# Gated linear attention: state scaling moved to ScalarE, gate product and store to GpSimd, transposes before the output

## The edit

ScalarE makes `sc` and scales `d_ps` into `dm`, each in two activations with a per-partition factor. The mask by `halves` goes from the prompt steps; only the diagonal 64x128 blocks of the state are updated, in four operations. GpSimd multiplies the normalized output by the gate and issues the store; `o1` has two buffers. TensorE transposes the next q and k before the output, and its wait ahead of `o_ps` is for `o1` in place of `ob`. VectorE scales the next q and k before it masks the scores.

```diff
-        o1 = ph.sb("o1", [P, BVW])
+        o1 = ph.sb("o1", [P, 2, BVW])
 # GpSimd
+            def gate(t):
+                n = SAMPLE if is_sample(t) else P
+                pool.wait_ge(o1_ready, t.now)
+                pool.wait_ge(gr_ready, t.now)
+                if number(t) != 0:
+                    pool.wait_ge(o_stored[t.prev.p], t.prev.dma)
+                pool.tensor_tensor(ob[0:n, t.p, :], o1[0:n, t.p, :], gr[0:n, t.p, :], ALU.mult).then_inc(ob_ready, 1)
+                pool.wait_ge(ob_ready, t.now)
+                pool.dma_start(OB[t.t][0:n], ob[0:n, t.p, :]).then_inc(o_stored[t.p], 16)
             def step(t):
                 pool.wait_ge(zb_loaded[t.p], t.dma)
                 pool.wait_ge(ob_ready, t.back2)
                 pool.tensor_tensor(gr[:, t.p, :], zb[:, t.p, CR:CR + BVW],
                                    gout[:, :, :].rearrange("p h v -> p (h v)"), ALU.mult).then_inc(gr_ready, 1)
+                if number(t) != 0:
+                    gate(t.prev)
 # ScalarE
-            def store(t):
-                act.wait_ge(ob_ready, t.now)
-                act.dma_start(OB[t.t][0:n], ob[0:n, t.p, :]).then_inc(o_stored[t.p], 16)
+            def scale_state(t):
+                act.wait_ge(b_exp, t.now)
+                act.wait_ge(st_ready, t.back1)
+                act.wait_ge(o_ready, t.back1)
+                for j in range(NP):
+                    ins = act.activation(sc[:, j, :], st[:, j, :], ACT.Copy, scale=ec[:, t.p, j, 0:1])
+                ins.then_inc(sc_ready, 1)
+            def scale_update(t):
+                act.wait_ge(d_ready, t.now)
+                act.wait_ge(st_ready, t.back1)
+                for j in range(NP):
+                    ins = act.activation(dm[:, j, :], d_ps[:, j * VW:(j + 1) * VW], ACT.Copy, scale=ec[:, t.p, j, 2:3])
+                ins.then_inc(dm_ready, 1)
             def step(t):
+                if not is_sample(t):
+                    scale_state(t)
                 if number(t) != 0:
                     square(t.prev)
                 if not is_sample(t):
                     exps(t.next)
+                    scale_update(t)
                     take_qkT(t.next)
-                if number(t) != 0:
-                    store(t.prev)
 # VectorE, outputs(t, n)
-                dve.tensor_tensor(o1[0:n, :]..., o_ps[t.p][0:n, :]..., across(ors[0:n, :], BV), ALU.mult)
-                dve.drain()
-                dve.wait_ge(gr_ready, t.now)
-                dve.wait_ge(o_stored[t.p], t.dma)
-                dve.tensor_tensor(ob[0:n, t.p, :], o1[0:n, :], gr[0:n, t.p, :], ALU.mult).then_inc(ob_ready, 1)
+                dve.wait_ge(ob_ready, t.back2)
+                dve.tensor_tensor(o1[0:n, t.p, :]..., o_ps[t.p][0:n, :]..., across(ors[0:n, :], BV), ALU.mult
+                                  ).then_inc(o1_ready, 1)
 # VectorE, step(t)
-                dve.tensor_tensor(sc[:, :, :], st[:, :, :], e[:, :, 0:1].to_broadcast([P, NP, VW]), ALU.mult
-                                  ).then_inc(sc_ready, 1)
+                scale_qk(t.next)
                 mask_att(t, P, tri[:, :])
-                scale_qk(t.next)
-                dve.wait_ge(d_ready, t.now)
-                dve.tensor_tensor(dm[:, :, :], d_ps[:, :]..., halves[:, :, :, :]..., ALU.mult)
-                dve.drain()
-                dve.tensor_tensor(dm[:, :, :], dm[:, :, :], e[:, :, 2:3].to_broadcast([P, NP, VW]), ALU.mult)
+                dve.wait_ge(dm_ready, t.now)
+                dve.wait_ge(sc_ready, t.now)
                 for j in range(NP):
-                    if j == 0:
-                        dve.drain()
-                    ins = dve.scalar_tensor_tensor(st[:, j, :], st[:, j, :], e[:, j, 1:2], dm[:, j, :],
-                                                   ALU.mult, ALU.add)
+                    for e in range(2):
+                        k, v = slice(e * BK, (e + 1) * BK), slice(e * BV, (e + 1) * BV)
+                        ins = dve.scalar_tensor_tensor(st[k, j, v], st[k, j, v], ec[k, t.p, j, 1:2], dm[k, j, v],
+                                                       ALU.mult, ALU.add)
                 ins.then_inc(st_ready, 1)
 # TensorE, step(t)
-                pe.wait_ge(st_ready, t.back1)
+                pe.wait_ge(dm_ready, t.back1)
...
                 scores(t, P)
+                turn_qk(t.next)
                 pe.wait_ge(sc_ready, t.now)
                 pe.wait_ge(att_masked, t.now)
-                pe.wait_ge(ob_ready, t.back2)
+                pe.wait_ge(o1_ready, t.back2)
...
                 ins.then_inc(o_ready, 1)
-                turn_qk(t.next)
```

More of the change, by code:

```diff
@@ L887, in gla @@
         zf_loaded, zb_loaded = ph.loads("zf_loaded"), ph.loads("zb_loaded")
-        o_stored = ph.stores("o_stored")
+        o_stored = ph.loads("o_stored")
         s_stored = ph.load("s_stored")
@@ L895, in gla @@
             "st_ready", "o_squared", "o_summed", "gr_ready", "ob_ready"))
+        dm_ready, o1_ready = ph.event("dm_ready"), ph.event("o1_ready")
         q_masked, d8_ready, d8_used = ph.load("q_masked"), ph.load("d8_ready"), ph.load("d8_used")
@@ L990, in step @@
                                    gout[:, :, :].rearrange("p h v -> p (h v)"), ALU.mult).then_inc(gr_ready, 1)
-            all_steps(pool, NT, step)
+                if number(t) != 0:
+                    gate(t.prev)
+            tiles(pool, step)
+            gate(at(pool, NT - 1))
+            for p, n in enumerate(((NT + 1) // 2, NT // 2)):
+                pool.wait_ge(o_stored[p], 16 * n)
         @block.scalar
@@ L1019, in square @@
                 act.activation(osq[0:n, :], o_ps[t.p][0:n, :], ACT.Square).then_inc(o_squared, 1)
-            def store(t):
-                n = SAMPLE if is_sample(t) else P
-                act.wait_ge(ob_ready, t.now)
-                act.dma_start(OB[t.t][0:n], ob[0:n, t.p, :]).then_inc(o_stored[t.p], 16)
+            def scale_state(t):
[11 more added lines that the diff above has]
+                ins.then_inc(dm_ready, 1)
             def step(t):
+                if not is_sample(t):
+                    scale_state(t)
                 if number(t) != 0:
@@ L1038, in _ @@
             square(at(act, NT - 1))
-            store(at(act, NT - 1))
-            for p, n in enumerate(((NT + 1) // 2, NT // 2)):
-                act.wait_ge(o_stored[p], 16 * n + 16)
         @block.vector
@@ L1073, in outputs @@
                 dve.drain()
-                dve.tensor_tensor(o1[0:n, :].rearrange("p (h v) -> p h v", v=BV),
-                                  o_ps[t.p][0:n, :].rearrange("p (h v) -> p h v", v=BV), across(ors[0:n, :], BV), ALU.mult)
-                dve.drain()
-                dve.wait_ge(gr_ready, t.now)
-                dve.wait_ge(o_stored[t.p], t.dma)
-                dve.tensor_tensor(ob[0:n, t.p, :], o1[0:n, :], gr[0:n, t.p, :], ALU.mult).then_inc(ob_ready, 1)
+                dve.wait_ge(ob_ready, t.back2)
+                dve.tensor_tensor(o1[0:n, t.p, :].rearrange("p (h v) -> p h v", v=BV),
+                                  o_ps[t.p][0:n, :].rearrange("p (h v) -> p h v", v=BV), across(ors[0:n, :], BV), ALU.mult
+                                  ).then_inc(o1_ready, 1)
             def step(t):
@@ L1086, in step @@
                     return
-                e = ec[:, t.p, :, :]
-                dve.wait_ge(b_exp, t.now)
-                dve.wait_ge(o_ready, t.back1)
-                dve.tensor_tensor(sc[:, :, :], st[:, :, :], e[:, :, 0:1].to_broadcast([P, NP, VW]), ALU.mult
-                                  ).then_inc(sc_ready, 1)
-                mask_att(t, P, tri[:, :])
-                scale_qk(t.next)
-                dve.wait_ge(d_ready, t.now)
-                dve.tensor_tensor(dm[:, :, :], d_ps[:, :].rearrange("p (j v) -> p j v", j=NP),
-                                  halves[:, :, :, :].rearrange("p j e v -> p j (e v)"), ALU.mult)
-                dve.drain()
-                dve.tensor_tensor(dm[:, :, :], dm[:, :, :], e[:, :, 2:3].to_broadcast([P, NP, VW]), ALU.mult)
+                scale_qk(t.next)
+                mask_att(t, P, tri[:, :])
+                dve.wait_ge(dm_ready, t.now)
+                dve.wait_ge(sc_ready, t.now)
                 for j in range(NP):
-                    if j == 0:
-                        dve.drain()
-                    ins = dve.scalar_tensor_tensor(st[:, j, :], st[:, j, :], e[:, j, 1:2], dm[:, j, :],
-                                                   ALU.mult, ALU.add)
+                    for e in range(2):
+                        k, v = slice(e * BK, (e + 1) * BK), slice(e * BV, (e + 1) * BV)
+                        ins = dve.scalar_tensor_tensor(st[k, j, v], st[k, j, v], ec[k, t.p, j, 1:2], dm[k, j, v],
+                                                       ALU.mult, ALU.add)
                 ins.then_inc(st_ready, 1)
```

## The program it belongs to

```python
def step(state, inp):                      # per chunk of tokens
    qc, kc, vc, gc = inp
    b = jnp.cumsum(gc, axis=2)
    o_inter = jnp.einsum('bhck,bhkv->bhcv', qc * jnp.exp(b), state)
    rel = jnp.where(causal[:, :, None], b[:, :, :, None, :] - b[:, :, None, :, :], -jnp.inf)
    att = jnp.einsum('bhtk,bhsk,bhtsk->bhts', qc, kc, jnp.exp(rel))
    o = o_inter + jnp.einsum('bhts,bhsv->bhtv', att, vc)
    b_last = b[:, :, -1:, :]
    new_state = jnp.exp(b_last[:, :, 0, :])[..., None] * state + jnp.einsum(
        'bhsk,bhsv->bhkv', kc * jnp.exp(b_last - b), vc)
    return new_state, o
# after it, per head: o_b = rmsnorm(o, gla_out_g) * silu(br)
```

## The kernel as it stood

| | |
|---|---|
| median of 3 runs | 10393.97 us (10389.65 to 10396.26) |
| profiled execution, first to last instruction (span) | 10390.8 us |
| busy over the span: TensorE, VectorE, ScalarE, GpSimd | 91%, 68%, 45%, 7% |
| first and last state scaling in `gla` (L1090) | 2278.6 us, 2604.8 us |
| mean granted TensorE clock in 2280 to 2604 us | 0.83 of full |

### Profiler output for the unedited kernel

The page is one execution under the profiler, slowest core; times in us unless marked ns, Lnnn a source line. Parts: engine busy times, 40 slices in busy tenths (PEclk is TensorE's granted clock), DMA queues, the critical chain, the costliest instruction groups (busy, mean ns, idle before and its releaser), DMA issues.

```text
span 10390.8 us, 141444 instructions
## 1 busy us (share of the span) xinstructions
PE 9450.8 (91%) x42008; PEld 6801.5 (65%) x42009; DVE 7043.7 (68%) x11477; ACT 4718.9 (45%) x7253; POOL 751.2 (7%) x624
## 2 busy tenths in 40 slices
PE   6989989976769999958999999999999999999996
PEld 5768868865324555535777777777777777777774
DVE  4445545558425565537888888888888888888885
ACT  1213346641101111112666666666666666666664
POOL 0100000011000000000000000000000000000001
PEclk9999989988779999969999999999999999999998
DMA  7321133333431111111333342333333342423333
GB/s 276 132 83 72 72 116 125 126 111 112 146 123 60 67 63 63 52 38 70 112 110 124 96 135 87 119 101 119 101 119 102 121 144 93 138 84 119 101 119 87
DMA packets 286130, 1101.36 MB, mean 106 GB/s; under 512 B 42899, under 2 KB 53254, under 8 KB 246118
## 3 DMA queue, kind: packets, MB, share of 16 engines
q1 hardware_dynamic: 177606, 756.89, 20.2%
q0 software_dynamic: 54576, 196.54, 8.1%
q10 hardware_dynamic: 53872, 147.02, 3.9%
HBM read 2722.46 MB, written 288.92 MB: 290 GB/s over the span
## 4 chain that ended last, share of the span: by engine, by line
PE 53%; SPq 0%; DMA 0%; issue 0%; DVE 0%; POOLq 0%; DVEq 0%; ACT 0%; POOL 0%; ACTq 0%
PE ex_hps L2807 20%; PE ex_yps L2807 16%; PE ex_hps L2819 15%; PE ex_tps L2795 3%; DMA out<-ex_y,ex_to 0%; SPq L2524 0%; SPq L2518 0%; DMA ex_xg<-x_rows,ex_idx 0%; SPq L2519 0%; DMA ex_gt<-slot_gates 0%; SPq L2541 0%; POOLq L2444 0%; SPq L2551 0%; DVE ex_y L2754 0%; DVE ex_lin L2762 0%
## 5 line engine op out<-in xcount | busy, mean ns | idle before, releaser
L2714 DVE TENSOR_TENSOR ex_w_lo<-ex_w,ex_w_hi 128x1024 fp32r<-128x1024 f32 x1500 | 1753.9, 1219 | 117.3 <-ACT ex_w_hi L2631 91.3
L2631 ACT ACTIVATE ex_w_hi<-ex_w 128x1024 fp32r<-128x1024 f32 x1500 | 1505.5, 1054 | 209.8 <-PE ex_hps L2807 193.9
L2819 PE MATMUL ex_hps<-ex_w,ex_xT 128*128 128x512 f32 x3600 | 1571.1, 593 | 2.2 <-ACT ex_xT_hi L2655 1.6
L2721 DVE TENSOR_TENSOR ex_w_lo<-ex_w,ex_w_hi 128x1024 fp32r<-128x1024 f32 x1192 | 1445.3, 1223 | 131.2 <-ACT ex_w_hi L2639 21.4
L2639 ACT ACTIVATE ex_w_hi<-ex_w 128x1024 fp32r<-128x1024 f32 x1192 | 1266.3, 1062 | 333.9 <-PE ex_hps L2807 277.8
L2819 PEld LDWEIGHTS ex_hps<-ex_w,ex_xT 128*128 128x128 f32 x3600 | 683.6, 190 | 805.1 <-issue 791.7
L2807 PE MATMUL ex_hps<-ex_w_hi,ex_xT_hi 128*128 128x512 f32 x3000 | 938.6, 394 | 0.0
L2807 PE MATMUL ex_hps<-ex_w_lo,ex_xT_hi 128*128 128x512 f32 x3000 | 927.3, 390 | 0.0
L2807 PE MATMUL ex_hps<-ex_w_hi,ex_xT_lo 128*128 128x512 f32 x3000 | 924.3, 389 | 0.0
L2807 PE MATMUL ex_yps<-ex_w_hi,ex_aT_hi 128*128 128x512 f32 x2384 | 747.6, 395 | 0.0
L2679 ACT ACTIVATE ex_hb<-ex_glu 128x1024 f32<-128x1024 f32 x150 | 176.2, 1175 | 1235.6 <-DVE ex_glu L2759 1235.6
(11 more groups left out here) (427 smaller groups left out, 13752.0 us busy)
## 6 DMA issues: line engine op xcount, KB each, us to landing
ex_w<-in_exp_w SPq DMA_DIRECT2D x648, 2048.0 KB
ex_w<-in_exp_w SPq DMA_DIRECT2D x644, 1024.0 KB
ex_b<-in_exp_b SPq DMA_DIRECT2D x162, 1024.0 KB
ex_b<-in_exp_b SPq DMA_DIRECT2D x161, 512.0 KB
dl_qkv<-z_rows SPq DMA_DIRECT2D x96, 512.0 KB
p_x<-in_x_prompt SPq DMA_DIRECT2D x64, 512.0 KB
out<-in_cache_swa_k SPq DMA_DIRECT2D x8, 4080.0 KB
out<-in_cache_swa_v SPq DMA_DIRECT2D x8, 4080.0 KB
```

The source lines that it names most:

```text
L2631: act.activation(w_hi[:, u % RING, :], unit1(u), ACT.Copy).then_inc(u1_hi, 1)
L2714: dve.tensor_tensor(w_lo[:, u % RING, :], unit1(u), w_hi[:, u % RING, :], ALU.subtract).then_inc(u1_lo, 1)
L2721: dve.tensor_tensor(w_lo[:, (U1 + k) % RING, :], w2_sb[:, k, :], w_hi[:, (U1 + k) % RING, :], ALU.subtract).then_inc(u2_lo, 1)
L2819: ins = pe.matmul(h_ps[:, c * 512:(c + 1) * 512], xT[:, k, :], w1_sb[:, k, c * 512:(c + 1) * 512], start=(k == 0), stop=False, skip_group_ ...
```

## Timing with the edit

New time over old: 0.9967, so close to no change.

The changed kernel takes 10358.3 us, the median of 6 runs (10355.96 to 10360.97), against 10394.7 us for the kernel before, beside it on the same chip: a ratio of 0.9967 with a 95% interval of 0.9956 to 0.9979. That is 36 us less, where 64 us had been forecast; the time lies inside the forecast range of 10290 to 10365 us, 7 us from its slow end.

A forecast was written before the change was run, and what follows sets the result against it. VectorE's list was taken to bound the attention step: 3.9 us off, 0.2 and 0.9 to 1.8 back, with a ring as second bound. From 10.5 to 8.5 us a step saves 64 us over 32: 10330 us, range 10290 to 10365.

The forecast's parts named there:

- VectorE's list: Gated-linear-attention stage: VectorE's own work, about 8.5 us plus drains, bounds the step; after the change 7.7 to 8.6 us.
- Four passes off VectorE's list: Attention-stage step: state scaling, two passes over the update and gate product leave VectorE, 3.6 us, 3.9 with drains.
- Four small state updates: VectorE's state update in the attention stage: four small operations taken as 0.2 us dearer than two large ones.
- VectorE's passes held up by GpSimd's two products: Attention-stage step: contention with GpSimd's two products gives VectorE's other passes back an estimated 0.9 to 1.8 us.
- A ring as second bound: Attention-stage chain from output through ScalarE, VectorE's q/k scaling and TensorE's transposes to next output: 7.4 to 8.8 us.

## Afterwards

### Why the prediction was right in direction and half off in size

**The cause of the gain.** VectorE's list set the length of a step, and the two scalings that left it for ScalarE are what made the kernel faster. With only these two put back on VectorE, and the gate product and the order of the work as after the change, the kernel took 10388.4 us against 10394.1 for the kernel before, a ratio whose interval holds 1; with the whole change it took 10358.3 against 10394.7. Moving the two scalings and nothing else was not run. The prediction named VectorE as what bounds the step, and this held.

**What came back, and the shortfall.** The forecast was 8.5 us a step from 10.5, and 64 us in all; the steps went to 9.24 us and the kernel became 36 us faster. Most of what came back is GpSimd's doing: its two products of 1.26 and 1.28 us hold up VectorE. With both of them cut to 8 of 512 columns the step fell to 7.6 us. With both put on VectorE, which then does 1.4 us more work a step, the kernel took 10347.5 us, 11 us less than with the change, and its slowest execution (10351.2) was under the fastest with the change (10356.0). The page of the Trainium skill on SBUF (SBUF — State Buffer, Who interferes with whom) says that a VectorE instruction with two SBUF inputs contends with a GpSimd instruction that reads SBUF, that one with at most one such input does not outside its 2-port modes, and that the port pair which the two engines share is an exclusive lock. The traces agree: a pass over q with both inputs in SBUF took 1.27 us beside a product in place of 0.41, while a pass over 512 columns out of PSUM took its usual 0.68 us wholly inside one. But the forecast already held this loss: 8.5 us is what its list gives with 1.7 us of it (10.5 - 3.9 + 0.2 + 1.7), and 1.6 us were measured. The 0.7 us a step by which it missed lie in two other terms: the passes taken off VectorE with their drains were put 0.4 us too high, and the price of cutting the state update 0.3 us too low.

**The terms, step by step:**

- *Four passes off VectorE's list, 3.6 us, 3.9 with their drains (the state scaling, two passes over the update, the gate product).* In the kernel before they were busy (46.4 + 22.2 + 22.2 + 21.7)/32 = 3.5 us a step; the forecast took the state scaling by its median, 1.57 us, where its mean was 1.45. The drains did not show up as a gain: VectorE's gaps were 1.82 us a step before and after, as it now stands longer ahead of its pass over q (20.3 us in all of such time without a named releaser, where the first pass of the step had 11.9). This term was 0.4 us too large.
- *Four small state updates, taken as 0.2 us dearer than two large ones.* Without contention they cost 44.2 us against 28.2, 0.50 us a step. This term was 0.3 us too small: half the elements are more than eaten up by two more instructions.
- *VectorE's passes held up by GpSimd's two products, 0.9 to 1.8 us.* Measured as the growth of the state update and the pass over q against the run with the products cut to 8 columns, it is 1.05 + 0.56 = 1.6 us a step, inside the estimate. It had been read off the state scaling of the kernel before, 1.57 us by its median and 0.69 at least, and rightly: that pass ended 0.55 us behind the product both there and with the scalings back on VectorE. The loss eats the gate product's gain whole: with that product alone back on VectorE the kernel took 10362.6 us, no different.
- *A ring as second bound, 7.4 to 8.8 us a step: an output releases ScalarE's work, then VectorE scales q and k, TensorE transposes them, and the next output follows.* It wasn't what ended last: with the transposes put back behind the output the kernel took 10360.3 us, no change. With GpSimd's products cut down the step was 7.6 us and VectorE's gaps as long as with the change (1.74 and 1.75 us over 2285 to 2510 us), so the ring was then no longer than about 7.6 us, at a granted clock of 0.90 against 0.86. Its own length was not measured.

With the terms as measured, 10.5 - 3.5 + 0.5 + 1.6 = 9.1 us against 9.24; the 0.1 us left is not assigned. The two terms that were mis-sized erred to the same side. The measured 9.24 us lies outside what the forecast gave VectorE's list (7.7 to 8.6 us) and the ring (up to 8.8); that the time still fell inside the range of 10290 to 10365 us is owed to the width of that range.

**Why cutting the update in four costs.** The four 64x128 updates take 345 ns each and 1.43 us from the first start to the last end, longer than their sum of 1.38; the two 128x256 ones took 482 ns each and 0.88 us end to end, less than their sum of 0.96. So neighbours overlapped before and no longer do. That is about half of the 0.55 us between 0.88 and 1.43: had the three pairs of neighbours overlapped by 0.08 us each, the four would have taken an estimated 1.14 us. The other half is the length itself, as an update with half the columns takes 345 ns and not half of 482. The Trainium skill (VectorE: DVE Perf Modes, Two Vector instructions with no wait between them) gives a model in which an instruction is held until all earlier ones have finished where an input or its output starts in another group of 32 partitions than the last one from the same memory; here starts alternate between partition 0 and 64. The missing overlap agrees with it; another order of the four, both upper blocks and then both lower ones, was not tried.

### What to carry to other kernels

When VectorE bounds a loop, moving a pass to ScalarE takes it off the list, whereas a product moved to GpSimd can come back as waiting: price it by its whole GpSimd duration wherever the VectorE passes beside it read two SBUF operands. Here 1.6 us of the 2.5 us that the two products lasted came back, but a single pass lost 1.60 us to a product of 1.28 (2.01 in place of 0.41, with the scalings back on VectorE). A pass whose shortest time is far under its median, like the state scaling here at 0.69 and 1.57 us, is the sign to look for in the profile before the change, and the timeline tells which instruction of the other engine ends just before it. Where GpSimd must do the product, VectorE's passes out of PSUM are the ones to lay beside it; no run here arranged the work that way.

### What the runs showed of the hardware that was not expected

- How far behind the product a held pass ends is set by the pass. After the change the pass over q began 0.76 and 0.27 us behind the product's start in two steps in a row, took 0.78 and 1.27 us, and ended 0.28 us behind it both times; the state scaling, of 512 columns, ended 0.55 us behind it. So what VectorE loses depends on when GpSimd starts.
- The recorded start doesn't tell who goes first: a state update began at 2441.49 us, the product at 2441.53, and the product kept its 1.28 us while the four updates took 2.58 us in place of 1.43. GpSimd can lose as well: in the first step of the kernel before, the state scaling began at 2278.55 us and took 0.69 us, its minimum, and the product that began at 2278.64 took 1.74 us in place of 1.27.
- A gate product of 512 columns takes GpSimd 1.26 us and VectorE 0.69 us; of 8 columns GpSimd still takes 0.20 us.
